# Recurrent stage: each gate unit beside its own head, head 0 begun in the banded stage, and the output pair ahead of the last combination

## What was changed

The gate unit hg of head j becomes the fifth unit formed during head j, so head 0 has five units instead of four and head 7 one instead of two. VectorE and ScalarE prepare the gates, the query and the running sums of head 0 at the end of the banded stage; its tiles get places in memory that are free by then. In head 7 the one gate unit reports each quarter as read, so that tiles of the input can be overwritten and the weights of the output pair split piece by piece. The output pair runs over tiles 0 to 3 ahead of the last combination, over 4 and 5 behind it, and over the others behind the mean of the last head. Rounding and rests of the mixed result go in groups of four tiles into head 7.

Order of the units and TensorE:

```diff
 def rec_after(j):
 
-    return ([(n, 2, j + 1) for n in ("hf", "hb", "hq", "hv")] if j < 7 else []) + [("hg", 2, g) for g in GATES[j]]
+    return ([(n, 2, j + 1) for n in ("hf", "hb", "hq", "hv")] if j < 7 else []) + [("hg", 2, j)]
...
-OUT_PAIR = {UNIT["wo", l, 0]: l for l in range(DEPTH)}
+OUT_PAIR = {UNIT["wo", l, 0]: l for l in range(DEPTH + 1)}
...
+        def freeing(name, part):
+            size = KT // 4
+            if part == 0:
+                begin(UNIT[name])
+            mm = tiles(UNIT[name], part * size, part * size + size)
+            mm.then_inc(*pe.inc("read", 2, part))
+
+        for j in range(7):
             us = rec_after(j)
-            size = len(us)
             if j == 0:
-                quarters(us, 0, 6)
+                quarters(us, 0, 4)
             far(j)
-            if 0 < j < 7:
-                quarters(us, 0, size - 3)
+            quarters(us, *((4, 5) if j == 0 else (0, 2)))
             level(j, 0)
             values_in(j)
             if j:
                 finish(j - 1)
-            if 0 < j < 7:
-                quarters(us, size - 3, size - 1)
+                quarters(us, 2, 4)
             level(j, 1)
...
+            quarters(us, *((5, 6) if j == 0 else (4, 6)))
             level(j, 2)
...
             level(j, 7)
...
+            quarters(us, 12, 20)
             combine(j)
-        quarters(rec_after(7), 6, 7)
+        gate, pair = ("hg", 2, 7), (("wo", 2, 0), ("wo", 2, 1))
+        far(7)
+        freeing(gate, 0)
+        level(7, 0)
+        values_in(7)
+        finish(6)
+        level(7, 1)
+        freeing(gate, 1)
+        level(7, 2)
+        level(7, 3)
+        freeing(gate, 2)
+        level(7, 4)
+        level(7, 5)
+        unit(gate, 3, 4)
+        level(7, 6)
+        level(7, 7)
+        behind(pair, ("out", 2), 0, 4)
+        combine(7)
+        behind(pair, ("out", 2), 4, 6)
         finish(7)
-        quarters(rec_after(7), 7, 8)
-        behind((("wo", 2, 0), ("wo", 2, 1)), ("out", 2), 0, KT)
+        behind(pair, ("out", 2), 6, KT)
```

```diff
             scores(n + 3)
             evac(us[2], m.raw[2])
             turn(n + 2)
+            if i == 7:
+                rec_gates(0)
+                rec_query(0)
             turn(n + 3)
+            if i == 7:
+                rec_logs(0)
             evac(us[3], m.raw[3])
 
...
-        gates(0)
-        open_query(0)
-        logs(0)
         far(0)
         far_small(0)
         decays(0, 0)
...
-            for g in GATES[j]:
-                open_gate(g)
+            open_gate(j)
         output(6)
         decays(7, 1)
-        rstd_ln(6)
-        rstd_exp(6)
         values_in(7)
+        stage = ("out", 2)
         decays(7, 2)
         decays(7, 3)
+        a.wait_ge(*pe.at("read", 2, 0))
+        round_y(stage, 0, 4)
         decays(7, 4)
         decays(7, 5)
+        a.wait_ge(*pe.at("read", 2, 1))
+        round_y(stage, 4, 8)
         decays(7, 6)
-        open_gate(6)
+        open_gate(7)
+        rstd(q.th[0][:, :], q.th[1][:, :], "rec", 6)
         gather(7)
         near(7)
+        round_y(stage, 8, 12)
         output(7)
-        open_gate(7)
-        stage = ("out", 2)
-        round_y(stage, 0, 1)
-        round_y(stage, 1, 2)
-        round_y(stage, 2, 4)
-        rstd_ln(7)
-        rstd_exp(7)
-        round_y(stage, 4, 8)
         a.wait_ge(*dve.at("gated", 3, 6))
-        round_y(stage, 8, 12)
         round_y(stage, 12, KT - 1)
+        rstd(q.th[0][:, :], q.th[1][:, :], "rec", 7)
         a.wait_ge(*dve.at("gated", 3, 7))
         round_y(stage, KT - 1, KT)
```

```diff
             for n in range(NC):
                 scores(NC * i + n)
+            if i == 7:
+                v.wait_ge(*dve.now())
+                v.memset(m.rec.cum[:, :, :, 0:1], 0.0).then_inc(*dve.inc())
+                rec_gates(0)
+                rec_query(0)
+                rec_sums(0)
+                rec_rest(0)
             v.wait_ge(*pe.at("values", 2, i))
...
+        def open_gate(j):
+            rec_twice_silu(q.gz[:, :], m.raw[4], m.sumsq[:, :], "hg", j)
+
         def gate(j):
             y = m.y[:, 8 + j, :]
-            twice_silu(q.gz[:, :], m.raw[4], m.sumsq[:, :], "hg", j)
             v.wait_ge(*dve.now())
             v.scalar_tensor_tensor(y, y, 0.25, q.gz[:, :], ALU.mult, ALU.mult).then_inc(*dve.inc("gated", 3, j))
 
-        gates(0)
-        query(0)
-        sums(0)
-        rest(0)
         far(0)
         decays(0, 0)
         for j in range(7):
...
             level(j, 1)
             if j:
                 mean(j - 1)
-                for g in GATES[j - 1]:
-                    gate(g)
+                if j > 1:
+                    gate(j - 2)
+                open_gate(j - 1)
...
+        stage = ("out", 2)
         level(7, 0)
         level(7, 1)
+        level(7, 2)
         mean(6)
-        level(7, 2)
-        finish(6)
         level(7, 3)
+        gate(5)
+        open_gate(6)
         level(7, 4)
-        gate(5)
         level(7, 5)
         level(7, 6)
         level(7, 7)
+        low_flat(stage, 0, 4)
         blocks(7)
+        finish(6)
         gate(6)
-        stage = ("out", 2)
-        low(stage, 0, m.y[:, 0, :])
-        low(stage, 1, m.y[:, 1, :])
-        low_flat(stage, 2, 4)
+        low_flat(stage, 4, 8)
+        open_gate(7)
+        low_flat(stage, 8, 12)
         mean(7)
-        low_flat(stage, 4, 8)
+        low_flat(stage, 12, KT - 1)
         finish(7)
         gate(7)
-        low_flat(stage, 8, 12)
-        low_flat(stage, 12, KT - 1)
         low(stage, KT - 1, m.y[:, KT - 1, :])
```

More of the change, by code:

```diff
@@ L106, in __init__ @@
         self.x, self.xr = ([signal(f"{n}{b}", 16) for b in range(4)] for n in ("x", "xr"))
-GATES = ((), (0,), (1,), (2,), (3,), (4,), (5,), (6, 7))
 def att_after(l, h):
@@ L248, in __init__ @@
         self.att, self.out = Attention(self), Out(self)
-        self.band, self.rec, self.last = Banded(self), Recurrent(self), Last(self)
+        self.band = Banded(self)
+        self.rec, self.last = Recurrent(self), Last(self)
     def tile(self, name, shape, dt=F32):
@@ L343, in __init__ @@
         self.wT = [t(f"wT{c}", [P, NC, T]) for c in range(2)]
+        self.low_end = m.at
         m.at = m.norm.end
@@ L350, in __init__ @@
         self.half = [t(f"half{n}") for n in "qk"]
+        self.end = m.at
         assert m.at <= SBUF_END - 4 * NCON1
@@ L356, in __init__ @@
         t = m.stage("rec")
[L357 to L360, removed]
+        self.ex = [t(f"ex{b}", [P, 2, T]) for b in range(2)]
+        th0, self.vtok, kd1 = t("th0"), t("vtok", [P, NC, P]), t("kd1", [P, 2, T])
         self.lq, self.lk = [t(f"lq{b}") for b in range(2)], [t(f"lk{b}") for b in range(2)]
+        self.small, self.near, self.g2 = t("small", [P, 6, P]), t("near", [P, P]), t("g2", [P, 2, 2])
+        assert m.at <= m.band.low_end
+        m.at = m.band.low_end
+        self.gx = t("gx", [P, 2, T])
+        assert m.at <= m.norm.end
+        m.at = m.norm.end
+        self.qs = t("qs")
+        self.th = [th0, t("th1")]
+        self.kd = [t("kd0", [P, 2, T]), kd1]
+        self.lev = t("lev", [P, NLEV])
         weights = t("weights", [P, NC * (T + P)])
@@ L364, in __init__ @@
         self.diag = weights[:, :].rearrange("p (c n) -> p c n", n=T + P)
-        self.g2, self.small, self.near = t("g2", [P, 2, 2]), t("small", [P, 6, P]), t("near", [P, P])
-        self.gz, self.lev = t("gz"), t("lev", [P, NLEV])
+        assert m.at >= m.band.end
+        self.cum, self.gz = t("cum", [P, 2, NC, P + 1]), t("gz")
 class Last:
@@ L863, in finish @@
             t.matmul(bank[7][:, :], m.ones, q.th[0][:, :], start=True, stop=True).then_inc(*pe.inc("ms", "rec", j))
-        for j in range(8):
+        def freeing(name, part):
[5 more added lines that the diff above has]
+        for j in range(7):
             us = rec_after(j)
-            size = len(us)
             if j == 0:
-                quarters(us, 0, 6)
+                quarters(us, 0, 4)
             far(j)
-            if 0 < j < 7:
-                quarters(us, 0, size - 3)
+            quarters(us, *((4, 5) if j == 0 else (0, 2)))
             level(j, 0)
@@ L876, in recurrent @@
                 finish(j - 1)
-            if 0 < j < 7:
-                quarters(us, size - 3, size - 1)
+                quarters(us, 2, 4)
             level(j, 1)
[L880 to L885, removed]
-            level(j, 2)
[L887 to L892, removed]
@@ L893, in recurrent @@
-            level(j, 3)
[L894 to L899, removed]
-            level(j, 4)
[L901 to L906, removed]
-            level(j, 5)
[L908 to L913, removed]
+            quarters(us, *((5, 6) if j == 0 else (4, 6)))
@@ L914, in recurrent @@
+            level(j, 2)
+            quarters(us, 6, 8)
+            level(j, 3)
+            quarters(us, 8, 9)
+            level(j, 4)
+            quarters(us, 9, 11)
+            level(j, 5)
+            quarters(us, 11, 12)
             level(j, 6)
```

(67 more changed lines are left out.)

## The computation

```python
def hgrn2_direction(qh, vh, f_logit, lb):
    f = lb + (1.0 - lb) * jax.nn.sigmoid(f_logit)
    return hgrn2_chunk_scan(qh, 1.0 - f, vh, jnp.log(f))
...
    aq, ak, av, ag, hq, hf_f, hf_b, hv, hg = jnp.split(rmsnorm_2(h, g_pre) @ w_in, SPLIT_IDX, axis=-1)
...
    qh, vh = jax.nn.silu(heads(hq, HG_HEADS)), heads(hv, HG_HEADS)
    o_fw = hgrn2_direction(qh, vh, heads(hf_f, HG_HEADS), lb_f)
    o_bw = jnp.flip(hgrn2_direction(jnp.flip(qh, 1), jnp.flip(vh, 1),
                                    jnp.flip(heads(hf_b, HG_HEADS), 1), lb_b), 1)
    o_hg = rmsnorm_2(o_fw + o_bw, g_hg).reshape(B, S, HG_W)
    y_hg = o_hg * jax.nn.silu(hg)
    h = h + rmsnorm_2(jnp.concatenate([y_att, y_hg], axis=-1) @ w_out, g_post)
```

## Baseline

| quantity | before |
|---|---|
| time, median of 3 runs | 3165.94 us (3164.91 to 3169.05) |
| the profiled execution: time, span | 3168.32 us, 3167.0 us |
| TensorE (PE) busy | 3012.2 us, 95% |
| GpSimd (POOL) busy | 1971.5 us, 62% |
| VectorE (DVE) busy | 1772.1 us, 56% |
| ScalarE (ACT) busy | 1007.3 us, 32% |
| granted TensorE clock, whole span | 0.985 |

### One profiled run, no edit

One profiled execution on the slowest core, in us unless ns is written; L12 is line 12 of the kernel. 1 busy time (PEld: TensorE's weight loads), 2 busy tenths in 40 slices (PEclk: granted clock), 3 DMA queues, 4 the chain that ended last, 5 costly groups with the idle time before them and its releaser, 6 DMA issues.

```text
span 3167.0 us, 39581 instructions
## 1 busy us (share of the span) xinstructions
PE 3012.2 (95%) x15184; PEld 2359.0 (74%) x15184; DVE 1772.1 (56%) x2397; ACT 1007.3 (32%) x1720; POOL 1971.5 (62%) x1860
## 2 busy tenths in 40 slices
PE   7999999999999999999998999999899999799997
PEld 5787777788778878777876777776677777588686
DVE  5754897751484569777128433335678888500512
ACT  5333223330233331333012322224444444311422
POOL 5566576577676667756768565554566676277363
PEclk9999999999999999999999999999999999899998
DMA  5222222233223322222422222222122222232122
GB/s 205 87 107 101 82 98 87 80 138 121 107 93 110 111 77 98 85 87 87 178 98 95 84 69 83 76 75 72 56 79 78 70 81 73 106 108 93 66 91 83
DMA packets 60876, 298.67 MB, mean 94 GB/s; under 512 B 6512, under 2 KB 7408, under 8 KB 31248
## 3 DMA queue, kind: packets, MB, share of 16 engines
q1 hardware_dynamic: 38496, 251.67, 22.9%
q10 hardware_dynamic: 22192, 44.48, 4.1%
HBM read 274.04 MB, written 16.84 MB: 92 GB/s over the span
## 4 chain that ended last, share of the span: by engine, by line
PE 75%; DVE 16%; ACT 5%; issue 2%; POOL 1%; ACTq 1%; DMA 0%; DVEq 0%; POOLq 0%
PE bank L423 65%; DVE h_lo L1809 1%; PE bank L765 1%; DVE rec_ex L2408 1%; DVE norm_y L1848 1%; PE bank L782 1%; PE bank L774 1%; POOL w_lo L2574 1%; ACT att_sc L1310 1%; PE bank L858 1%; DVE rec_lk L2421 1%; DVE rec_cum L2380 1%; DVE rec_lq L2419 1%; DVE bank L1880 1%; PE bank L833 1%
## 5 line engine op out<-in xcount | busy, mean ns | idle before, releaser
L423 PE MATMUL bank<-h_hi,w_lo 128*128 128x512 f32 x3712 | 1507.6, 406 | 46.9 <-POOL w_lo L2574 19.5
L423 PE MATMUL bank<-h_hi,w_hi 128*128 128x512 f32 x3712 | 1458.7, 393 | 0.0
L423 PE MATMUL bank<-h_lo,w_hi 128*128 128x512 f32 x3712 | 1457.1, 393 | 0.0
L2572 POOL TENSOR_SCALAR w_hi<-w_raw 128x512 fp32r<-128x512 f32 x928 | 698.3, 752 | 1080.4 <-PE bank L423 1000.3
L2574 POOL TENSOR_TENSOR w_lo<-w_raw,w_hi 128x512 fp32r<-128x512 f32 x928 | 1295.8, 1396 | 77.5
L423 PEld LDWEIGHTS bank<-h_hi,w_lo 128*128 128x128 f32 x3712 | 703.3, 189 | 260.3 <-issue 50.8
L423 PEld LDWEIGHTS bank<-h_hi,w_hi 128*128 128x128 f32 x3712 | 702.9, 189 | 152.2
L423 PEld LDWEIGHTS bank<-h_lo,w_hi 128*128 128x128 f32 x3712 | 704.3, 190 | 147.5 <-issue 10.6
L1022 ACT ACTIVATE raw<-bank 128x512 f32<-128x512 f32 x148 | 88.5, 598 | 397.6 <-PE bank L423 360.0
L2079 DVE SCALAR_TENSOR_TENSOR bank<-cfm_up,par,bank 128x512 f32<-128x512 f32 x232 | 175.4, 756 | 8.3
L1795 DVE TENSOR_TENSOR sumsq<-sumsq,bank 128x512 f32<-128x512 f32 x80 | 55.0, 687 | 184.5 <-ACT bank L1708 150.1
(11 more groups left out here) (364 smaller groups left out, 2747.0 us busy)
## 6 DMA issues: line engine op xcount, KB each, us to landing
w_raw<-in_wall SPq DMA_DIRECT2D x230, 1024.0 KB, 4.9
x_scratch<-xT ACTq DMA_DIRECT2D x12, 1024.0 KB, 5.4
xT<-x_scratch ACTq DMA_DIRECT2D x12, 1024.0 KB, 8.1
ssd_abc<-acs_scratch ACTq DMA_DIRECT2D x16, 512.0 KB, 3.8
first_xin<-in_x SPq DMA_DIRECT2D x4, 1024.0 KB, 11.0
out<-last_z SPq DMA_DIRECT2D x4, 1024.0 KB, 4.1
w_raw<-in_wall SPq DMA_DIRECT2D x8, 256.0 KB, 9.9
att_tq<-att_uq ACTq DMA_DIRECT2D x32, 64.0 KB
```

What stands on the lines that cost most here:

```text
L423: mm = t.matmul(bank[BANK[u]][:, :], w[:, CS16[k]], h[:, k, :], start=(k == 0 and w is m.w_lo[b]), stop=(k == KT - 1 and w is m.w_hi[b] an ...
L2572: g.tensor_scalar(m.w_hi[b][:, part], m.w_raw[b][:, part], 1.0, 1.0, ALU.mult, ALU.mult).then_inc(*s.hi.inc(u, n))
```

## A guess before measuring

The prediction took TensorE, busy 95% of the span, to bound the kernel, so only idle time and slow clock could be won back. 14 us at head 0 and 16 at head 7 gave 3166 - 30 = 3136 us, range 3123 to 3149.

## On the chip

Change in run time: -0.52%.

| | before | after |
|---|---|---|
| time, median of 4 runs | 3167.19 us (3164.91 to 3169.05) | 3151.06 us (3149.39 to 3153.55) |
| ratio after / before, 95% interval | | 0.9948, 0.9936 to 0.9961 |
| span of the profiled execution | 3167.0 us | 3148.4 us |
| TensorE / VectorE busy | 3012.2 / 1772.1 us | 3005.9 / 1796.6 us |
| granted TensorE clock, whole span | 0.985 | 0.988 |

A forecast was written before the change was run, and what follows sets the result against it.

The forecast's parts named there:

- an extra unit would vanish in head 0's idle time: Head 0: the gate unit taken from the end (48 products, 10.9 us) fills TensorE's idle time there.
- the output pair would run while the last rests are formed: Head 7: the pair starts before the head's own combination, so most of its 22 us runs while rests are formed.
- The waits between the levels: Head 7: up to level 7 VectorE still sets the pace with four quarters as filler, so idle time remains.
- both terms of the sum: Gains at the two ends of the recurrent stage: 14 us back around head 0 and 16 us around head 7.
- For the end 16 us: Around head 7: 16 us back of 20.1 us idle, about 11 us of slow clock and the 2.2 us gap.
- For head 0 it was 14 us: Around head 0: 14 us back of 20.4 us idle and about 6 us of slow clock.
- starting the head early in the banded stage: Head 0's gate work begun in the banded stage lets far products start after four quarters of projection, near 2188, not 2197.3.
- a range of 26 us: Whole kernel: predicted time between 3123 and 3149 us around 3136 us, with a chance of 0.94 of being faster.

The follow-up runs named there:

- a second trace of the same kernel: The changed kernel run once more with no edit, beside the kernel before on one chip: 3140.13 us, ratio 0.9929; profiled span 3148.3 us.
- six traces: Kernel before, changed kernel twice, and three variants: head 0 begun in the recurrent stage, output pair at the end, gate units moved alone; heads 1 to 6 took 419.3 to 430.3 us.
- another kernel with the same code up to there: The changed kernel with the whole output pair put behind the last head's mean: 3152.84 us, ratio 0.9964 against the kernel before.

## Afterwards

### Why the prediction was right in kind and its time too low

The main cause of the gain is that output-gate and output-pair products now fill time in which TensorE had waited for VectorE and ScalarE. TensorE makes the same products in head 0 (first head of the recurrent stage) and at the end (from its last head to the first eight units of the last product) taken together. It stood idle there 38.9 us before and 21.1 us after, and the products took 6.6 us less, at a granted clock of 0.96 and 0.95 instead of 0.91 and 0.92.

Step by step, by these parts of the traces: with each gate unit moved to its own head and nothing else the two parts took 9.3 us less. Rounding and rests in groups of four, with the next weights split while the pair runs, took another 6.2 us off the end (144.9 to 138.7), and running six of the pair's sixteen tiles around the last combination 9.0 us more (to 129.7). The median times of one chip give 7.2, 3.1 and 12.7 us for the same steps (3163.1, 3155.9, 3152.8 and 3140.1 us). They are less sure: the intervals behind the 3.1 us overlap, that step also holds head 0's early start, and the runs of the last two kernels spread over 9 and 15 us.

Right: the place and the kind of gain. The forecast said that an extra unit would vanish in head 0's idle time, and it did: head 0 took 79.0 us with five units and 78.3 us with four. TensorE had stood 7.2 us for the near blocks (tiles that ScalarE prepares for the head's combination with the values) at that head's end, and three more quarters of a unit now run there. It also said that the output pair would run while the last rests are formed. These are TensorE's waits at the end (total, times, longest), before:

```profile
PE bank L846 <- DVE rec_lk L2421: 5.8, 1, 5.8
PE bank L851 <- DVE rec_lk L2421: 5.3, 2, 3.4
PE bank L423 <- DVE h_lo L1815: 4.6, 1, 4.6
PE bank L423 <- DVE h_lo L1809: 3.0, 1, 3.0
PE bank L423 <- POOL w_lo L2574: 1.5, 1, 1.5
PE bank L858 <- ACT rec_weights L1550: 1.3, 1, 1.3
```

and after:

```profile
PE bank L861 <- DVE rec_lk L2425: 7.7, 2, 4.1
PE bank L856 <- DVE rec_lk L2425: 3.7, 2, 2.6
PE bank L868 <- ACT rec_weights L1556: 0.9, 1, 0.9
```

All the waits for rests (L1815, L1809: 7.6 us) and for the next weights (L2574: 1.5 us) are gone, and the sum fell from 21.5 to 12.3 us. The waits between the levels, which VectorE paces, stayed: 11.1 us before, 11.4 after, as the forecast had said. The pair's own share is another than forecast, though. With the whole pair put back behind the last head's mean no wait for a rest came back, and the end took 9.0 us more, with TensorE standing 6.7 us ahead of the last combination and 1.4 us ahead of the mean. So the earlier rounding and rests took away the waits for rests, and the pair's tiles fill the waits for the last head itself.

Wrong, first: both terms of the sum were too large, 30 us where the traces gave 24.4 us. For the end 16 us had been counted beside the gate unit that left. The end became 25.2 us shorter, of which 10.9 are that unit (48 products), so the term was 14.3 us (13.1 us in a second trace of the same kernel). For head 0 it was 14 us: 10.9 for the unit, which leaves 3 us for starting the head early in the banded stage. Head 0 took the unit's 10.9 us in and became 0.8 us longer, so it gave 10.1 us (11.9 us in the second trace), about what the unit alone gives. The far products did come 7.6 us earlier, counted from the banded stage's end, but level 7, the last of the levels ahead of the combination, ended at 52.0 us instead of 51.8. With the start put back alone the kernel took 3139.9 us, and 3140.1 us with it; head 0 took 77.7 us, and 75.7 to 79.0 us in three traces with the early start.

The rows show three things that used up the early start; what each is worth was not tested alone. TensorE has twelve quarters to form ahead of level 7 either way (eleven before the change). Four instead of six ahead of the far products leaves eight behind them, three more than before, and three quarters are 8.2 us. ScalarE began the far exponentials only at 2187.44 us, after 8.7 us without work, though the sums that they start from were ready at 2183.5 us: in the program they stand behind the end of the banded stage, whose last product on VectorE (xT) ran at 2186.22 us. And VectorE's work met GpSimd's split of the weights. Its timeline before, and then after:

```profile
2176.96 0.69 DVE L2348 TENSOR_TENSOR xT<-bank,band_gz 128x512 f32<-128x512 f32 x1 [13.12 <-PE bank L782]
...
2185.34 3.86 DVE L2380 TENSOR_TENSOR_SCAN rec_cum<-con,rec_gx 128x128 f32<-128x128 f32 x8
...
2197.30 3.82 DVE L2408 TENSOR_TENSOR rec_ex<-rec_cum 128x512 f32<-128x512 f32 x4
```

```profile
2177.33 6.13 DVE L2277 TENSOR_TENSOR_SCAN rec_cum<-con,rec_gx 128x128 f32<-128x128 f32 x8
...
2186.22 0.69 DVE L2390 TENSOR_TENSOR xT<-bank,band_gz 128x512 f32<-128x512 f32 x1
...
2193.11 5.38 DVE L2412 TENSOR_TENSOR rec_ex<-rec_cum 128x512 f32<-128x512 f32 x4
```

Eight scans took 3.86 us before and 6.13 us after, four subtractions 3.82 and 5.38 us. GpSimd was splitting weights from 2178.26 us on in the second case; before, it had paused from 2181.3 to 2188.2 us, around the scans. From the scans to the two subtractions behind the first level the same instructions took VectorE 22.1 us instead of 18.1, although the four products ahead of the far blocks, which now fall into a pause of GpSimd, won 2.2 us of it. The product that takes one input from PSUM (xT<-bank) took 0.69 us both times, though GpSimd worked beside it. The Trainium skill (SBUF — State Buffer, section "Who interferes with whom") says that a VectorE instruction with two SBUF inputs contends with a GpSimd instruction that reads SBUF, and one with at most one such input, outside the modes that use both ports, does not; these rows agree.

Wrong, second: the step from the two parts to the whole time, with a range of 26 us. The span fell by 18.6 us, 11.4 us short of 30. The two terms make 5.6 us of that (3.9 in head 0, 1.7 at the end), and 1.5 us were lost behind the changed part; heads 1 to 6 gave back 0.4 us. The other 4.8 us were gone before the change began, in code that did not change. As far as the traces show that is chance: a second trace of the same program lost nothing at that place, and another kernel with the same code up to there ended the banded stage only 0.3 us later than the kernel before. The same program took 3149.4 to 3153.6 us in one set of runs and 3134.8 to 3149.6 in another, and six traces gave 419.3 to 430.3 us for heads 1 to 6, where TensorE's work is the same in all of them. A range around one pair of numbers should have had room for that: 3151 lies 2 us above it. That the second set, at 3140, lies inside is partly luck of the level: the kernel before took 3163 us beside it, and the gain was 23.0 us there, not 30. What sets the level of a whole set of runs was not found out.

### What to carry to other kernels

Where one engine's serial chain paces a stage, as in head 0 here, starting the chain earlier is worth only what arrives at the point where the busiest engine next has to wait. Look for the longest wait there and put independent work of that length in front of it: the three quarters ahead of the near blocks, the six tiles of the pair around the last combination. Compare traces part by part between landmarks of the work, not at fixed times, or a few microseconds of chance ahead of the change (4.8 us here) are booked on it.

### What the hardware showed that was not expected

The granted clock falls to its lower level (0.5, 1.2 of 2.4 GHz) for a few microseconds at a time, at places many of which differ from one execution to the next. In heads 1 to 6, where TensorE's work is the same in all six traces, it was low for 6.8 us in the trace that took 419.3 us there, for 10.2 and 13.7 us in those of the changed kernel and the kernel before (426.6 and 426.9 us), and for 20.5 us in the three others (429.6 to 430.3 us). Of the 11.0 us between the extremes 6.5 are TensorE's busy time (406.8 and 413.3 us) and 4.6 its waits.

Near 2965 us (2984.5 before) TensorE waits 2.65 us for ScalarE (last_yo), the same in the traces before and after. Right behind that wait the next 24 products took 7.2 to 7.3 us in all four traces with the new order of rounding and rests, the first of them with the clock at its lower level, and 5.7 us in both with the old one, with the clock at its full level. The rest of the kernel, from the transposes behind the last product's first eight units on, took 332.6 us in the four and 331.1 in the two. So these 1.5 us come with the new order; why is open, since the code there is the same.
